# A fused transformer pair on one core: the SBUF layout moved to multiples of 512 bytes

## What was changed

No instruction is added, removed or moved in the order. Four kinds of edit change addresses alone: an unused tensor `lead` of 896 bytes per partition is put ahead of everything, further unused ones (`pad0` to `pad4`) stand between tensors, and `iota`, `negtri`, `mask_r`, `negtri_r` and `onesm` are declared earlier, ahead of the small tensors. The tensors that TensorE reads then begin at multiples of 512 bytes in each partition. From the sizes in front of them (rounded up to 32 bytes) one gets where they began before: `x`, `raw`, `w_hi`, `w_lo`, `a_hi`, `a_lo` and `ident` 128 bytes past such a multiple, and `f_hi`, `m_hi`, `mf_hi`, `xg_hi` and their `_lo` partners 224 bytes past one.

```diff
+        sb("lead", [P, 224])
         x = sb("x", [P, NB, D])
         raw = sb("raw", [P, NRAW, GRAN])
         w_hi = sb("w_hi", [P, NSPLIT, GRAN], F32R)
...
         ident_r = sb("ident_r", [P, P], F32R)
+        iota = sb("iota", [P, P])
+        sb("pad0", [P, 128])
+        negtri = sb("negtri", [P, NB, S])
+        mask_r = sb("mask_r", [P, 2, NB, S], F32R)
         gcol = sb("gcol", [P, 8, KT])
...
         eps = sb("eps", [P, 1])
-        negtri = sb("negtri", [P, NB, S])
-        iota = sb("iota", [P, P])
-        mask_r = sb("mask_r", [P, 2, NB, S], F32R)
+        sb("pad1", [P, 104])
...
         nmax = sb("nmax", [P, 2, NB], stack=mixers)
+        sb("pad2", [P, 32], stack=mixers)
...
         proj1 = sb("proj1", [P, NB, 2572], stack=layer)
+        sb("pad3", [P, 104], stack=layer)
         kvm1 = sb("kvm1", [P, NB, 512], stack=layer)
         decay = sb("decay", [P, FOX_HEADS, S], stack=layer)
+        negtri_r = sb("negtri_r", [P, NB, S], F32R, stack=layer)
...
-        negtri_r = sb("negtri_r", [P, NB, S], F32R, stack=layer)
...
         glu = sb("glu", [P, CONV_TILES, S + DW_K - 1], stack=layer)
+        sb("pad4", [P, 72], stack=layer)
         kvm2 = sb("kvm2", [P, NB, 512], stack=layer)
...
         stat = sb("stat", [P, 3, S], stack=layer)
+        onesm = sb("onesm", [P, P], stack=layer)
...
-        onesm = sb("onesm", [P, P], stack=layer)
```

## What the kernel has to compute

```python
x = first_block(x, ...)      # attention + short conv + pooling mixers, then a two-matrix MLP
x = second_block(x, mem,...) # layer 0: forget attention (12 heads) + memory attention, SwiGLU
                             # layer 1: depthwise conv (31 taps) + memory attention, MoE

def swiglu(h, w_gate, w_up, w_down):
    return (jax.nn.silu(h @ w_gate) * (h @ w_up)) @ w_down

def moe_swiglu(h, w_router, w_gate, w_up, w_down):
    logits = (xt @ w_router).astype(jnp.float32)
    top_logit, top_idx = lax.top_k(logits, TOP_K)        # top 2 of 8 experts
    gates = jax.nn.softmax(top_logit, axis=-1)
    ...                                                  # tokens sorted by expert
    ys = lax.map(expert_block, (xs, block_expert))       # swiglu, expert width 3584
    ...                                                  # weighted, scattered back
```

## Where the time went without the edit

| | us or as named |
|---|---|
| time, median of 3 runs | 1953.34 (1951.93 to 1957.11) |
| span of the profiled execution | 1954.7 |
| PE busy | 1894.4 (97%) |
| PE weight loads busy | 1535.8 (79%) |
| VectorE, ScalarE busy | 1343.9 (69%), 1159.5 (59%) |
| chain that ended last | PE 93%, VectorE 4%, ScalarE 1%, DMA 1% |
| 1200 to 1400 us, in the experts | PE busy 199.83 (890 matmuls), granted clock 1.00, DMA share 0.96, 349 GB/s |
| 300 to 400 us, first MLP | PE busy 100.00 (508 matmuls), granted clock 0.95, DMA share 0.47, 147 GB/s |

### One profiled run, no edit

One profiled execution on the slowest core, in us unless ns is written; L12 is line 12 of the kernel. 1 busy time (PEld: TensorE's weight loads), 2 busy tenths in 40 slices (PEclk: granted clock), 3 DMA queues, 4 the chain that ended last, 5 costly groups with the idle time before them and its releaser, 6 DMA issues.

```text
span 1954.7 us, 23074 instructions
## 1 busy us (share of the span) xinstructions
PE 1894.4 (97%) x8490; PEld 1535.8 (79%) x8490; DVE 1343.9 (69%) x1228; ACT 1159.5 (59%) x1131; POOL 46.8 (2%) x45
## 2 busy tenths in 40 slices
PE   7999999999999999888999999999999999999998
PEld 6777888987778888766887887878878878788786
DVE  5554444553355545656888888888888888788887
ACT  4435454553354344654776767767677767677775
POOL 0000000030000001001000000000000000000000
PEclk9779999895799999887999999999999999999999
DMA  9515554450255555113998999989989999899996
GB/s 323 177 65 194 173 176 136 141 173 1 65 194 177 189 169 179 43 34 109 345 365 310 357 343 334 359 318 355 361 315 354 336 339 361 319 357 350 326 349 230
DMA packets 222959, 478.87 MB, mean 245 GB/s; under 512 B 11560, under 2 KB 44720, under 8 KB 222904
## 3 DMA queue, kind: packets, MB, share of 16 engines
q1 hardware_dynamic: 216864, 470.99, 68.2%
q10 hardware_dynamic: 6040, 7.13, 1.1%
HBM read 477.02 MB, written 2.64 MB: 245 GB/s over the span
## 4 chain that ended last, share of the span: by engine, by line
PE 93%; DVE 4%; ACT 1%; issue 1%; DMA 1%; POOL 0%; DVEq 0%; SPq 0%; ACTq 0%
PE bank L532 26%; PE bank L535 26%; PE bank L533 26%; PE bank L650 2%; PE bank L526 2%; PE bank L858 2%; PE bank L928 2%; PE bank L678 2%; PE bank L936 1%; PE bank L959 1%; PE bank L665 1%; DVE w_lo L1863 1%; DVE w_lo L1436 1%; PE bank L653 1%; DMA raw<-in_w_in 0%
## 5 line engine op out<-in xcount | busy, mean ns | idle before, releaser
L1863 DVE TENSOR_TENSOR w_lo<-raw,w_hi 128x2048 fp32r<-128x2048 f32 x336 | 764.8, 2290 | 143.7 <-ACT w_hi L1380 142.3
L1380 ACT ACTIVATE w_hi<-raw 128x2048 fp32r<-128x2048 f32 x336 | 640.7, 1919 | 201.9 <-PE bank L535 201.8
L1436 DVE TENSOR_TENSOR w_lo<-raw,w_hi 128x2048 fp32r<-128x2048 f32 (+3 forms) x118 | 254.8, 2165 | 198.9 <-ACT w_hi L1029 198.8
L532 PE MATMUL bank<-w_hi,xg_hi 128*128 128x512 f32 x896 | 363.8, 406 | 2.7 <-DVE xg_lo L1832 1.5
L533 PE MATMUL bank<-w_lo,xg_hi 128*128 128x512 f32 x896 | 355.8, 397 | 0.0
L535 PE MATMUL bank<-w_hi,xg_lo 128*128 128x512 f32 x896 | 355.6, 397 | 0.0
L1029 ACT ACTIVATE w_hi<-raw 128x2048 fp32r<-128x2048 f32 (+3 forms) x118 | 213.2, 1813 | 122.4 <-PE bank L535 111.7
L532 PE MATMUL bank<-w_hi,a_hi 128*128 128x512 f32 (+3 forms) x672 | 259.2, 386 | 18.0 <-DVE a_lo L1782 7.4
L533 PE MATMUL bank<-w_lo,a_hi 128*128 128x512 f32 (+3 forms) x672 | 255.9, 381 | 0.0
L535 PE MATMUL bank<-w_hi,a_lo 128*128 128x512 f32 (+3 forms) x672 | 255.8, 381 | 0.0
L532 PEld LDWEIGHTS bank<-w_hi,xg_hi 128*128 128x128 f32 x896 | 169.4, 189 | 46.2 <-DVE w_lo L1863 4.3
(11 more groups left out here) (233 smaller groups left out, 1888.7 us busy)
## 6 DMA issues: line engine op xcount, KB each, us to landing
raw<-in_moe_w_gate SPq DMA_DIRECT2D x114, 1024.0 KB, 6.9
raw<-in_moe_w_up SPq DMA_DIRECT2D x113, 1024.0 KB, 7.0
raw<-in_moe_w_down SPq DMA_DIRECT2D x112, 1024.0 KB, 6.3
raw<-in_w_mlp SPq DMA_DIRECT2D x32, 1024.0 KB, 5.3
raw<-in_ffn_w_gate SPq DMA_DIRECT2D x22, 512.0 KB, 4.0
raw<-in_ffn_w_up SPq DMA_DIRECT2D x22, 512.0 KB, 5.0
raw<-in_ffn_w_down SPq DMA_DIRECT2D x11, 1024.0 KB, 4.9
raw<-in_w_in SPq DMA_DIRECT2D x10, 1024.0 KB, 13.8
```

The source lines that it names most:

```text
L532: pe.matmul(o, hi, h, start=start, stop=False)
L1380: act.activation(w_hi[:, g % NSPLIT, :], raw_at(g, GRAN), ACT.Copy).then_inc(hi_made, 1)
L1436: dve.tensor_tensor(w_lo[:, g % NSPLIT, 0:n], raw_at(g, n), w_hi[:, g % NSPLIT, 0:n].bitcast(F32), ALU.subtract).then_inc(lo_made, 1)
L1863: dve.tensor_tensor(w_lo[:, g % NSPLIT, :], raw_at(g, GRAN), w_hi[:, g % NSPLIT, :].bitcast(F32), ALU.subtract).then_inc(lo_made, 1)
```

## A guess before measuring

TensorE was taken to bound the kernel, at 93% of the chain of waits. No term was summed into the forecast: work, order and waits stay, so 1952 us was expected, range 1920 to 1960 us.

## On the chip

The kernel now needs 1.6% less time.

The kernel now takes 1923.7 us, median of 4 runs (1916.5 to 1925.6), against 1952.6 us before: a ratio of 0.984, 95% interval 0.982 to 0.987. It is about 29 us faster. The profiled execution of after had 0.954, that of before 0.951, which is about 191 us of its span at the lower of the two clock levels against 177, so the difference of the two spans flatters the change a little.

The account below looks back on a forecast made before the run.

Parts of the forecast that it names:

- What bounds the kernel: Whole kernel: TensorE, busy 1894 of 1955 us; gains only from shorter distances between matmul starts or its 60 us idle.
- The likeliest time, 1952 us: Whole kernel: work, order and every wait stay, so 1952 us; within 0.3% was given 0.57.
- The traffic of the other engines and the DMA: SBUF traffic, heavier in the experts, offered as an example of what besides the address makes part of the excess.
- The smaller gain, 24 us and 1929 us: Experts: only tiles loaded as weights matter; 6 ns back on 4032 matmuls, 1929 us; faster by over 0.3%: 0.33.
- All of the excess gone, 1837 us: Wide matmuls: bad start address costs all excess; 81 us from experts, 35 us from others, 1837 us; not believed.
- The slower end, 1965 us: Experts: equal offsets make TensorE's reads meet other writes more often, 3 ns on 4032 matmuls, 12 us; slower: 0.10.
- The taps as evidence: Taps: moving-operand starts shift by 4 bytes, yet shortest and median durations are 377 and 378 ns; called weak.

## Looking back

### Why the prediction was right and where it missed

**What bounds the kernel: right.** It was said that TensorE bounds it and that the change can only act through the distance between matmul starts. The expert stage lost 21.9 us of 1031.9 and the two MLPs 5.2 us while TensorE did the same matmuls in the same order, and the chain of waits kept its shares. It was also said that every wait stays. That missed by little: TensorE's weight loads waited for VectorE's `w_lo` 45 times in the experts instead of 7, which took 3.9 us of the gain back.

**The likeliest time, 1952 us: missed, by 28 us.** It was argued that the address doesn't matter because, in the projections, the distance changes between 0.231 and 0.227 us among tiles with the same start. That observation is sound and still holds in the kernel after (of the projections' distances, 113 of 1473 are 230 ns or more, against 183 of 1472 before, at a mean of 227.1 and 227.4 ns). But it shows only that something besides the address costs time; it was taken as evidence against the address. And the tiles looked at were those that lay 0 bytes from the streamed ones modulo 256 already, which the change couldn't help. The traffic of the other engines and the DMA was named as the reason why the experts were slower than the projections. It isn't: after the change the experts, with no less traffic (343 GB/s against 335), run at 227.5 ns, as the projections do. The f tiles of the first MLP showed this before any run, had they been read: 234.1 ns beside the 227.6 of `a`, alternating with it in the same stage.

**The smaller gain, 24 us and 1929 us: right in size, wrong in mechanism.** This branch took the 6 ns between experts and projections as the price of the expert tiles' start, times 4032 matmuls. Measured were 6.7 ns on 2688 and 6.2 ns on 1344, 26 us, of which short waits for VectorE's `w_lo` took 3.9 us back; the branch left out the `f` and `m` tiles, 744 matmuls at about 7 ns, 5 us more. The two omissions nearly cancel, which is luck. But it laid the price on the start of the tile loaded as weights (224 against 128). With those tiles put 256 bytes past a multiple of 512 and all else as before, the expert matmuls fell only from 234.2 to 232.6 ns; with the same 256 bytes in the layout of after they took 227.5 ns. The tiles' own start was the same, and only that of the streamed tiles differed. Moving the streamed tiles alone by 32 bytes, in the layout of after, gave 1957.2 us against 1952.4 before at an equal clock. The range of 1920 to 1960 us holds the measured 1923.7 because it reached down past this branch, not because the mechanism was known.

**All of the excess gone, 1837 us: rightly refused.** 512 columns take 213 ns at 2.4 GHz (arithmetic), and no mean of any layout tried was under 226 ns in the 512-column matmuls of one tensor. What the remaining 14 ns are stays open; the start addresses tried don't remove them. By the Trainium skill, TensorE: Matmul & The Clock Gate, section "Wait — 56ns, not 53.3ns?", back-to-back matmuls of 512 columns start 215.7 ns apart when warm; no trace here shows a value that low between two of the fp32r matmuls of 512 columns, and here each matmul stands with a weight load of its own.

**The slower end, 1965 us, by tiles at equal offsets meeting other engines' writes: the opposite happened.** Equal offsets of the tiles that TensorE itself reads are what is fast.

**The taps as evidence: of no use.** Their durations, 377 and 378 ns at minimum and median over starts that shift by 4 bytes, were read as a weak sign that a start doesn't matter. They have 256 columns, 107 ns at full clock, and the timeline of the kernel before has 16 of them in 3.62 us from 819.66 us on, at a granted clock of 1.00: (3.62 - 0.38) / 15 = 0.216 us from start to start, twice what the stream needs and close to the 0.189 us of a weight load. So the load most likely sets their pace, and a delay of the stream would not be seen in them; no run tested this.

**The main cause.** While one matmul streams its 512 columns, TensorE already loads the next 128x128 tile of weights. The timeline of the kernel before, PE and its weight loads, in the experts:

```profile
1503.96 0.40 PE L533 MATMUL bank<-w_lo,xg_hi 128*128 128x512 f32 x1
1503.96 0.19 PEld L535 LDWEIGHTS bank<-w_hi,xg_lo 128*128 128x128 f32 x1
1504.20 0.39 PE L535 MATMUL bank<-w_hi,xg_lo 128*128 128x512 f32 x1
1504.20 0.19 PEld L532 LDWEIGHTS bank<-w_hi,xg_hi 128*128 128x128 f32 x1
```

Each load begins within about 0.01 us of a matmul's start and lasts 0.19 us, so TensorE reads two places of SBUF at once for most of the matmul. What decides the pace is how far the addresses at which these two tiles begin lie apart modulo 256 bytes. With this distance at 0 a 512-column matmul costs 227 to 228 ns, at the 160 of the kernel before 234 ns, on the 4776 matmuls that load tiles of `xg`, `mf`, `f` and `m`; those of `a` had the distance 0 already. So the expert stage, at full clock in both but for its first 3 to 4 us, went from 1031.9 to 1010.0 us. The change brought the distance to 0 everywhere; that every tile begins at a multiple of 512 was its way to do so and is not needed. The proof is the layout with the streamed tiles and the experts' and MLP's weights tiles all at 32 bytes past a multiple of 512: those matmuls kept 227.1 to 227.6 ns, while the projections, whose weights tiles stayed at 0, slowed from 227.1 to 233.3 ns. That the two reads hinder each other is inferred from this dependence on both addresses; how they do was not shown. They don't even keep their distance while they run, since 128 columns are loaded in 0.19 us while 512 stream in little more. The order of the costs (a distance of 64 costs 2 ns, 32 and 160 cost 6 to 7) is not explained either.

The Trainium skill, SBUF — State Buffer, section "A bandwidth-pool intuition that's wrong (but worth ruling out)", gives TensorE a second, independent read port for the weight loads beside that of the moving operand. If independent means that the two reads leave each other alone, every layout would take the time of the best one. The runs don't agree with that: 227 and 233 ns from start to start, by nothing but the distance between the starts of what the two read. The measurement decides; whether they meet at a port or behind it no run here shows.

### What to carry to other kernels

Where TensorE is the limit and every matmul brings its own weight load, lay the stationary and the moving tensors at the same offset modulo 256 bytes; small tensors between large ones are what broke it here, and a few bytes of padding mend it. This was measured for fp32r matmuls of 512 columns with 128x128 weights, and for no other form. To find such a cost, compare the distance between starts of matmuls of equal shape, tensor by tensor within one stage: `a` at 227 and `f` at 234 ns side by side were the whole story in the trace of before. And when moving A helps, move B alone and then both together before writing a rule about A.

### What the runs showed of the hardware

- Two fp32r matmul streams of the same shape differ by 3% in pace from SBUF addresses alone (227.3 and 233.3 ns in one execution, `xg` and `a` with the streamed tiles and those of `xg` at 32 bytes and `a` at 0), with the modelled mean duration of a weight load unchanged (194 and 193 ns for `a`, 189 and 188 ns for `xg`, before and after).
- With the two tiles' starts 32 bytes apart modulo 256, a matmul costs nearly as much more as with 160 (6 and 7 ns); with 64 it costs 2 ns more.
- With a distance of 0 nearly every matmul follows the last after 226 or 227 ns (2104 of 2507 for `xg` in the kernel after); at 160 none does.
- The granted clock varies from one execution of the same kernel to the next and moves the time by as much as the change does. Of the kernel before, four executions with a mean granted clock of 0.969 to 0.970 took 1925.6 to 1927.2 us, and 17 with 0.952 to 0.955 took 1948.8 to 1957.6. The stretch from 400 to 500 us, with many small matmuls, differs much. The windows view of the kernel after (columns: stretch, its length, PE, PEld, DVE, ACT and POOL busy with counts, granted clock, DMA share, GB/s):

```profile
400.00:500.00 100.00, 95.47 (x409) 77.27 (x407) 37.52 (x115) 40.83 (x103) 7.72 (x5) 0.63 0.15 51
```

The same window of the layout of before with the tiles of `xg`, `mf`, `f` and `m` moved from 224 to 256 bytes past a multiple of 512, in an execution with a mean granted clock of 0.969:

```profile
400.00:500.00 100.00, 91.56 (x497) 74.77 (x496) 47.65 (x124) 46.96 (x109) 8.70 (x5) 0.88 0.23 74
```

The clock has two levels, 1.2 and 2.4 GHz; 0.63 against 0.88 means that 74 and 24 us of these 100 were spent at the lower. The second kernel's profiled execution took 1920.7 us although its matmuls in the experts were as slow as 232.6 ns. A single time, read without its clock, would have credited that layout with the whole gain.
